# P V of the differential attention in row halves of TensorE, and the sums of both maps on TensorE throughout

### Which function is being tuned?

```python
def block(qi):                       # one block of queries
    sc = jnp.einsum('bhcqd,bhcsd->bhcqs', qi, k).astype(jnp.float32) * scale   # c = 2 maps, d = 64
    p = jax.nn.softmax(sc, axis=-1)
    diff = (p[:, :, 0] - lam * p[:, :, 1]).astype(v.dtype)
    return jnp.einsum('bhqs,bhse->bhqe', diff, v)                              # e = 128
...
ob = rms_norm(ob, subln_b[l]) * (1.0 - lambda_init)
```

### Which lines change?

- P V of part B: each matmul of 128 rows becomes two of 64 rows, on the upper and the lower half of the array. The two maps always sit on different halves: a first pair (map 0 on half e, map 1 on the other, e alternating from step to step) and a second pair with the halves exchanged. The second pair of a step is issued one step later, just ahead of the first pair of the next step, behind a wait on a semaphore for the first pair's end.
- The sums: map 0 of part B is summed by matmuls with ones as in part A, 8 matmuls of 32 columns in four steps where there were 4. VectorE's addition in each step, the f32 matmul with ones at the chunk's end, the eviction of its result and its own transfer to DRAM are gone, and so is ScalarE's wait for the addition.
- VectorE's other work in part B waits for P V of fixed steps, as in part A.

```diff
-        a = Sems(nc, es, "a_", "s p pv lb acc oc oev lev lout l8 sum8 l2 r8 rsc rb oaT L0 l0c ddx ddy dds dsq ss ssc sso c4 cln crs rso rsb obT")
...
@@ -804,20 +801,11 @@
         def at_sp_sums(sp, ch):
 
             sp.wait_ge(a.lev, ch + 1)
-            if ch < 16:
...
-            else:
-                n = ch - 16
-                sp.dma_start(out=lB_scr.ap()[n:n + 1, 512:2560].rearrange("o (j n) -> (o j) n", j=4), in_=l1c[0:128:32, :]).then_inc(a.lout, 16)
-                sp.wait_ge(a.l0c, n + 1)
-                sp.dma_start(out=lB_scr.ap()[n:n + 1, 0:512], in_=l0c[:]).then_inc(a.lout, 16)
-                sp.wait_ge(a.lout, 256 + 32 * (n + 1))
+            sp.dma_start(out=l_scr.ap()[ch:ch + 1, :].rearrange("o (j n) -> (o j) n", j=4), in_=l1c[0:128:32, :]).then_inc(a.lout, 16)
+            sp.wait_ge(a.lout, 16 * (ch + 1))
...
             pe.matmul(Sg[:, 512:1024], lhsT=kTs[sl][64:128, t * 128:(t + 1) * 128], rhs=qT_all[64:128, u, cols],
                       start=True, stop=True).then_inc(a.s, 1)
 
-        def at_pe_sum0(pe, n):
-
-            pe.wait_ge(a.acc, 64 * (n + 1))
+        def at_pe_ss(pe, n, ss_ap):
+            pe.wait_ge(a.dsq, n + 1)
             if n >= 1:
                 pe.wait_ge(a.ssc, n)
-            pe.matmul(L0_ap, lhsT=ones_f[:], rhs=accL[n % 2][:], start=True, stop=True).then_inc(a.L0, 1)
-
-        def at_pe_ss(pe, n, ss_ap):
-            pe.wait_ge(a.dsq, n + 1)
-            pe.wait_ge(a.l0c, n + 1)
             pe.matmul(ss_ap, lhsT=ones_f[:], rhs=sq[:], start=True, stop=True).then_inc(a.ss, 1)
+
+        def at_pe_half(pe, g, e, start, stop):
+
+
+            V3 = Vs[slot_of[g // 256]][:, 0:64 * 128].rearrange("p (t c) -> p t c", c=128)
+            for mp, r0 in ((0, 64 * e), (1, 64 - 64 * e)):
+                ins = pe.matmul(O_ap[:, 512 * mp:512 * mp + 512], lhsT=V3[r0:r0 + 64, g % 64, :], rhs=p_sb[g % NPB][r0:r0 + 64, 512 * mp:512 * mp + 512],
+                                start=start, stop=stop)
+            return ins
+
+        def at_pe_first(pe, g):
+            at_pe_half(pe, g, g % 2, g % 64 == 0, False).then_inc(a.half, 1)
+
+        def at_pe_second(pe, g):
+
+            pe.wait_ge(a.half, g - GB + 1)
+            at_pe_half(pe, g, 1 - g % 2, False, g % 64 == 63).then_inc(a.pv, 1)
 
         def at_pe(pe):
             after_qg(pe)
@@ -912,8 +911,6 @@
                 sl = slot_of[u]
                 P = p_sb[g % NPB]
                 st, sp_ = t == 0, t == 63
-                if n >= 1 and st:
-                    at_pe_sum0(pe, n - 1)
                 pe.wait_ge(a.p, g + 1)
                 if st and ch >= 1:
                     pe.wait_ge(a.oev, ch)
@@ -928,24 +925,21 @@
                                             rhs=P[r0:r0 + 64, 512 * mp:512 * mp + 512], start=st, stop=sp_)
                     ins.then_inc(a.pv, 1)
                 else:
-                    V3 = Vs[sl][:, 0:64 * 128].rearrange("p (t c) -> p t c", c=128)
-                    pe.matmul(O_ap[:, 0:512], lhsT=V3[:, t, :], rhs=P[:, 0:512], start=st, stop=sp_)
-                    pe.matmul(O_ap[:, 512:1024], lhsT=V3[:, t, :], rhs=P[:, 512:1024], start=st, stop=sp_).then_inc(a.pv, 1)
+                    if not st:
+                        at_pe_second(pe, g - 1)
+                    at_pe_first(pe, g)
                 if t == 3 and ch >= 1:
                     pe.wait_ge(a.lev, ch)
-                if t % 4 == 3 and u < 4:
+                if t % 4 == 3:
                     for jj in range(8):
                         c0 = 32 * (jj % 4)
                         ins = pe.matmul(LB_ap[c0:c0 + 32, :], lhsT=ones_b[:, 0:32], rhs=p_sb[(g - 3 + jj // 2) % NPB][:, 512 * (jj % 2):512 * (jj % 2) + 512],
                                         start=(t == 3 and jj < 4), stop=(sp_ and jj >= 4))
                     ins.then_inc(a.lb, 1)
-                elif t % 4 == 3:
-                    for jj in range(4):
-                        ins = pe.matmul(LB_ap[32 * jj:32 * jj + 32, :], lhsT=ones_b[:, 0:32], rhs=p_sb[(g - 3 + jj) % NPB][:, 512:1024],
-                                        start=(t == 3), stop=sp_)
-                    ins.then_inc(a.lb, 1)
+                    if sp_ and u >= 4:
+                        at_pe_second(pe, g)
                 if n >= 1 and t == B_SS:
-                    at_pe_ss(pe, n - 1, L0_ap)
+                    at_pe_ss(pe, n - 1, SS_ap)
 
         def at_act_rs(act, n):
...
                 if g >= NPB:
                     act.wait_ge(a.pv, g - NPB + 1)
                     act.wait_ge(a.lb, (g - NPB) // 4 + 1)
-                if g - NPB >= GB:
-                    act.wait_ge(a.acc, g - NPB - GB + 1)
                 act.activation(out=p_sb[g % NPB][:], in_=Sb[g % 2][:], func=AF.Exp, scale=0.125).then_inc(a.p, 1)
...
-        def at_dve_l0c(dve, n):
-            dve.wait_ge(a.L0, n + 1)
-            if n >= 1:
-                dve.wait_ge(a.lout, 256 + 32 * n)
-            dve.tensor_copy(l0c[:], L0_ap[0:1, :]).then_inc(a.l0c, 1)
-
...
-            for g in range(GB, NSTEP):
-                t, ch = g % 64, g // 64
+            for ch in range(16, 32):
                 n = ch - 16
-                P, acc = p_sb[g % NPB], accL[n % 2]
-                dve.wait_ge(a.p, g + 1)
-                if t == 0:
-                    if n >= 2:
-                        dve.wait_ge(a.L0, n - 1)
-                    dve.tensor_copy(acc[:], P[:, 0:512]).then_inc(a.acc, 1)
+                for t in range(64):
+                    if n == 0 and t == B_R8:
+                        dve.wait_ge(a.pv, 64 * ch + t)
+                        at_dve_rA(dve, 15)
+                    if n == 0 and t == B_DD[0]:
+                        dve.wait_ge(a.pv, 64 * ch + t)
+                        at_dve_oaT(dve, 15)
+                    if n >= 1 and (t in (B_R8, B_SSC, B_OB) or t in B_DD):
+                        dve.wait_ge(a.pv, 64 * ch + t)
+                        if t == B_R8:
+                            at_dve_rB(dve, n - 1)
+                        if t in B_DD:
+                            at_dve_dd(dve, n - 1, B_DD.index(t))
+                        if t == B_SSC:
+                            at_dve_ssc(dve, n - 1, SS_ap)
+                        if t == B_OB:
+                            at_dve_ob(dve, n - 1)
+                dve.wait_ge(a.pv, 64 * (ch + 1))
+                if n == 0:
+                    dve.wait_ge(a.oaT, 16)
                 else:
-                    dve.wait_ge(a.acc, g - GB)
-                    dve.tensor_tensor(out=acc[:], in0=acc[:], in1=P[:, 0:512], op=ALU.add).then_inc(a.acc, 1)
-                if n == 0 and t == B_R8:
-                    at_dve_rA(dve, 15)
-                if n == 0 and t == B_DD[0]:
-                    at_dve_oaT(dve, 15)
-                if n >= 1:
-                    if t == B_L0C:
-                        at_dve_l0c(dve, n - 1)
-                    if t == B_R8:
-                        at_dve_rB(dve, n - 1)
-                    if t in B_DD:
-                        at_dve_dd(dve, n - 1, B_DD.index(t))
-                    if t == B_SSC:
-                        at_dve_ssc(dve, n - 1, L0_ap)
-                    if t == B_OB:
-                        at_dve_ob(dve, n - 1)
-                if t == 63:
-                    dve.wait_ge(a.pv, g + 1)
-                    if n == 0:
-                        dve.wait_ge(a.oaT, 16)
-                    else:
-                        dve.wait_ge(a.ddy, n)
-                    dve.tensor_copy(o_f[:], O_ap[:]).then_inc(a.oev, 1)
-                    at_dve_lev(dve, ch)
+                    dve.wait_ge(a.ddy, n)
+                dve.tensor_copy(o_f[:], O_ap[:]).then_inc(a.oev, 1)
+                at_dve_lev(dve, ch)
...
-            if t == 0:
-                at_pe_sum0(pe, 15)
-            else:
+            if t >= 1:
```

More of the change, by code:

```diff
@@ L107, in build_program @@
     g_scr = nc.dram_tensor("g_scr", [NOWN, 2048], BF16, kind="Internal")
-    lA_scr = nc.dram_tensor("lA_scr", [16, 4 * 512], F32, kind="Internal")
-    lB_scr = nc.dram_tensor("lB_scr", [16, 5 * 512], F32, kind="Internal")
+    l_scr = nc.dram_tensor("l_scr", [32, 4 * 512], F32, kind="Internal")
     r_scr = nc.dram_tensor("r_scr", [32, 1024], F32, kind="Internal")
@@ L773, in build_program @@
         l1c = m.put("l1c", [128, 512], F32)
-        l0c = m.put("l0c", [1, 512], F32)
         sq = m.put("sq", [128, 512], F32)
@@ L777, in build_program @@
         rs_f = m.put("rs_f", [128, 512], F32)
-        accL = m.many(2, "accL", [128, 512], F32)
-        l8 = m.put("l8", [128, 5, 4], F32)
+        l8 = m.put("l8", [128, 4, 4], F32)
         r8 = m.put("r8", [128, 2, 4], F32)
@@ L784, in build_program @@
         O_ap = PS[2]
-        L0_ap, LB_ap = PS[3][:, 0:512], PS[3][:, 512:1024]
+        SS_ap, LB_ap = PS[3][:, 0:512], PS[3][:, 512:1024]
         slot_of = {0: 0, 1: 0, 2: 0, 3: 0, 4: 1, 5: 0, 6: 1, 7: 0}
@@ L788, in build_program @@
         akv = [es.enter_context(nc.semaphore(f"a_kv{i}")) for i in range(2)]
```

(30 more changed lines are left out.)

### What does the profiler show before the change?

How to read it: one execution, slowest core, us unless ns; L and a number is a source line. 1 busy time by engine, 2 the same in 40 slices (tenths; PEclk the granted TensorE clock), 3 DMA queues, 4 the chain that set the end, 5 groups by cost and what they waited for, 6 DMA issues and landing times.

```text
span 3252.6 us, 66298 instructions; the slowest of 8 cores (3233.8 to 3252.6 us)
## 1 busy us (share of the span) xinstructions
PE 2878.2 (88%) x21351; PEld 1103.1 (34%) x21568; DVE 1422.4 (44%) x2235; ACT 2394.6 (74%) x2832; POOL 228.4 (7%) x154
## 2 busy tenths in 40 slices
PE   6888999777777777777899999999999999999999
PEld 3455544322222222222222222222222234444444
DVE  3666666000000001000377777777777777312212
ACT  4556645799999999999999999999999953311111
POOL 4445400000000000000000000000000000000000
PEclk9999999999999999999999999999999999999999
DMA  7666422312211111111311200020020037413212
GB/s 173 172 185 194 156 84 105 91 22 41 44 25 34 35 21 23 27 33 22 79 28 21 63 18 11 15 63 18 11 66 12 18 115 236 147 58 127 78 39 91
DMA packets 149707, 227.73 MB, mean 70 GB/s; under 512 B 71008, under 2 KB 109024, under 8 KB 145408
## 3 DMA queue, kind: packets, MB, share of 16 engines
q1 hardware_dynamic: 122464, 160.03, 15.8%
q0 software_dynamic: 26912, 63.44, 8.8%
HBM read 207.19 MB, written 68.16 MB: 85 GB/s over the span
## 4 chain that ended last, share of the span: by engine, by line
PE 51%; ACT 30%; issue 10%; DMA 5%; DVE 3%; ACTq 1%; SPq 0%; DVEq 0%; POOL 0%; POOLq 0%
ACT p_sb L970 28%; PE ps L886 6%; PE ps L932 5%; PE ps L1429 5%; PE ps L1412 5%; PE ps L1414 5%; PE ps L933 4%; PE ps L590 3%; PE ps L882 3%; DMA xt<-x_all 3%; PE ps L927 2%; PE ps L366 2%; PE ps L365 2%; PE ps L944 1%; PE ps L1210 1%
## 5 line engine op out<-in xcount | busy, mean ns | idle before, releaser
L970 ACT ACTIVATE p_sb<-ps 128x1024 bf16<-128x1024 f32 x2048 | 1934.2, 1027 | 101.3 <-PE ps L887 29.3
L1068 DVE TENSOR_TENSOR accL<-accL,p_sb 128x512 f32<-128x512 f32 x1008 | 696.7, 691 | 239.2 <-ACT p_sb L970 213.9
L882 PE MATMUL ps<-U,kTs 64*64 64x512 bf16 x4096 | 422.5, 397 | 214.0 <-ACT p_sb L970 186.7
L927 PE MATMUL ps<-p_sb,Vs 64*64 64x512 bf16 x4096 | 415.7, 379 | 18.9 <-DVE o_f L1055 18.9
L886 PE MATMUL ps<-U,kTs 64*128 64x512 bf16 x1024 | 388.0, 379 | 21.4 <-ACT p_sb L970 14.0
L933 PE MATMUL ps<-p_sb,Vs 128*128 128x512 bf16 x1024 | 388.1, 379 | 16.8 <-issue 11.6
L887 PE MATMUL ps<-U,kTs 64*128 64x512 bf16 x1024 | 395.5, 386 | 0.0
L932 PE MATMUL ps<-p_sb,Vs 128*128 128x512 bf16 x925 | 360.3, 389 | 0.4 <-ACT p_sb L970 0.3
L882 PEld LDWEIGHTS ps<-U,kTs 64*64 64x64 bf16 x4096 | 138.8, 103 | 607.4 <-issue 606.2
L1053 DVE COPY o_f<-ps 64x1024 f32<-64x1024 f32 x16 | 19.6, 1226 | 559.3 <-PE ps L927 559.3
L886 PEld LDWEIGHTS ps<-U,kTs 64*128 64x128 bf16 x1024 | 94.6, 92 | 427.7 <-issue 427.7
(11 more groups left out here) (168 smaller groups left out, 2940.0 us busy)
## 6 DMA issues: line engine op xcount, KB each, us to landing
xt<-x_all SPq DMA_DIRECT2D x64, 512.0 KB, 6.9
r_f<-r_scr SPq DMA_DIRECT2D x32, 512.0 KB, 3.6
tab<-tab_all SPq DMA_DIRECT2D x20, 512.0 KB, 8.6
kT_scr<-U SPq DMA_DIRECT2D x16, 640.0 KB, 4.2
kTs<-kT_scr SPq DMA_DIRECT2D x5, 2048.0 KB, 7.9
Wgs<-wgate_scr POOLq DMA_DIRECT2D x10, 1024.0 KB, 6.1
Wus<-wup_scr POOLq DMA_DIRECT2D x10, 1024.0 KB, 8.3
vB_scr<-vstB SPq DMA_DIRECT2D x16, 512.0 KB, 9.1
```

Source lines behind the costliest of these rows:

```text
L882: ins = pe.matmul(Sg[k0:k0 + 64, 512 * mp:512 * mp + 512], lhsT=kTs[sl][r0:r0 + 64, t * 128 + k0:t * 128 + k0 + 64], rhs=qT_all[r0:r0 + 64 ...
L927: ins = pe.matmul(O_ap[o0:o0 + 64, 512 * mp:512 * mp + 512], lhsT=V3[r0:r0 + 64, t, 65 * mp:65 * mp + 64], rhs=P[r0:r0 + 64, 512 * mp:512 ...
L970: act.activation(out=p_sb[g % NPB][:], in_=Sb[g % 2][:], func=AF.Exp, scale=0.125).then_inc(a.p, 1)
L1068: dve.tensor_tensor(out=acc[:], in0=acc[:], in1=P[:, 0:512], op=ALU.add).then_inc(a.acc, 1)
```

### How fast was the old version?

| what | value |
|---|---|
| time before, median of the runs | 3260.34 us (lowest 3258.26 us) |
| the profiled execution's own time | 3253.68 us |
| its span, slowest core | 3252.6 us (cores 3233.8 to 3252.6 us) |
| TensorE busy | 2878.2 us, 88% |
| ScalarE busy | 2394.6 us, 74% |
| VectorE busy | 1422.4 us, 44% |

### Did it help?

Change in run time: +0.6%.

The ratio of the changed kernel to the one before is 1.006, with a 95% interval of 1.0042 to 1.0078: 3275.76, 3278.18 and 3277.51 us against 3255.53 to 3260.34 us, some 19 us more. (The median over all runs, 3352.84 us, also holds executions in which the cores of one die ran at a lower clock; the comparisons leave those out.) The forecast was 59 us less.

A forecast was written before the change was run, and what follows sets the result against it. The prediction took ScalarE's exponentials as the floor. The differential part at the grouped-query part's pace (53 us) and the chunk's end (perhaps 6 us) summed to 59 us less, so 3201 us, range 3183 to 3230.

The forecast's parts named there:

- a mean against a mean: Differential part: TensorE needs 0.80 us a step, below the exponential's 0.945, so ScalarE is the floor.
- the two numbers that mattered: Differential part, TensorE: a plain step is 3 x 0.22 = 0.66 us; eight sum matmuls cost 0.55 us in four steps.
- the 0.945 us: ScalarE, both parts: an exponential costs the same, 739.5/782 and 777.3/824, 0.945 us.
- The step borrowed from the other attention: Differential part, 1024 steps: it would run at the grouped-query part's pace, gaining 0.052 us a step, 53 us.
- A term without a price: Differential part: the f32 matmul for the squares still stops TensorE once a chunk; no size given.
- a gain that did not come: Chunk's end: one eviction in series, one f32 matmul and one last transfer less give perhaps 6 us.
- Scores and P V of one tile shape: Differential part, TensorE: with both on 64x128 tiles, each pair takes 0.22 us; 0.1 us is the shape change's price.
- The feared case: Differential part: halves don't overlap when accumulating, P V costs 4 x 0.22 us, time near 3445 us; chance of slower 0.08.

### Why was the prediction wrong?

**The main cause.** The kernel got 0.6% slower because the change made the longest step of TensorE longer while it made the mean one shorter. In a step (128 keys) TensorE writes the scores of two maps for an exponential on ScalarE and then multiplies with V (P V); in every fourth step the eight sum matmuls stand between P V and the next scores. From scores to scores that step took 1.19 us before and takes 1.32 us now: P V in halves gave back about 0.1 us, four more sum matmuls added about 0.2. ScalarE has two buffers of scores, so it runs dry in that step for 0.23 us, where it was 0.16 us before. Four steps take 4.00 us instead of 3.93, a chunk of 64 steps 66.74 us instead of 65.65, and 16 chunks make 17.4 us of the 19 lost. With the same matmuls dealt out as four in every second step, four steps took 3.82 us, no regular gap showed, and the kernel took about 3229 us, 0.8% less than before; this one edit turned the loss into a gain, so the burst of sums is the cause.

**How the wait comes about.** In the changed kernel's trace a run of exponentials starts at 2004.78 us. Three of them take 2.85 us, so that a buffer of scores is free at 2007.63. Scores elsewhere in this trace start some 0.15 us after the exponential that frees their buffer, which would be 2007.78; they start at 2008.18, when the sums are through, 0.40 us late. The next exponential can start some 0.6 us after its scores, so with scores in time it could have started at 2008.38; ScalarE itself, which starts exponentials some 0.915 us apart when it is fed, could have gone on at 2008.44. It goes on at 2008.78: 0.06 us of the delay is covered and 0.34 lost. Of these 0.23 show as idle time, since the exponential under way ends at 2008.55. The Trainium skill, TensorE: Matmul & The Clock Gate, section Step-by-step: what each phase is for, says that matmuls stay in program order and only weight loads are pulled ahead; the trace agrees, the scores start when the sums are done, 0.55 us after they began, though their buffer had been free since 2007.63.

**The step that failed: a mean against a mean.** The prediction reckoned that TensorE would need 0.80 us a step on average, below the 0.945 us of an exponential, and concluded that ScalarE would no longer wait. The mean was nearly right: a plain step that does not wait takes 0.65 us (2028.53 to 2029.18 us) and the one with sums 1.32, (3 x 0.65 + 1.32) / 4 = 0.82. The conclusion did not follow. What TensorE has to spare in the short steps cannot be put by, because scores go only into a buffer that ScalarE has read, and two buffers hold hardly any reserve: an exponential takes 1.03 us, the scores start some 0.15 us after it, the next exponential on that buffer some 0.6 us after them, 1.78 us together, against 1.83 us for two exponentials 0.915 us apart. In the kernels with one step with sums in four, a length of 1.10 us makes four steps 3.86 us, 1.19 makes 3.93, 1.32 makes 4.00 and 1.41 makes 4.09, against about 3.66 without a wait. Each length costs, the shortest too. The prediction had the two numbers that mattered, 0.66 for scores and P V and 0.55 for the sums. Added up in one step, 1.21, they already exceed the 1.19 of the kernel before, and the change of tile shape between P V and the sums adds the rest. Nor was the 0.945 us, busy time by number, what a fed exponential costs; that is the 0.915 us.

**The step borrowed from the other attention.** The prediction let the differential part run at the pace of the grouped-query part, 0.971 us a step, because that part also has eight sum matmuls in four steps. But there P V uses quarters of the array and needs one pass where halves need two (0.34 us from P V to the sums against 0.53), and its step with sums takes 1.10 us (951.15 to 952.25 us in the trace before), 0.22 less than in the changed kernel. Three rows of the grouped-query part, from the trace before:

```profile
912.90 61.00 ACT L970 ACTIVATE p_sb<-ps 128x1024 bf16<-128x1024 f32 x64 [0.90 <-PE ps L927]
...
951.80 2.11 ACT L970 ACTIVATE p_sb<-ps 128x1024 bf16<-128x1024 f32 x2
...
953.81 1.93 ACT L970 ACTIVATE p_sb<-ps 128x1024 bf16<-128x1024 f32 x2
```

All 64 exponentials of a chunk stand in one row, but that part waits too: across the step with sums two of them take 2.11 us, the next two 1.93. Four steps take 3.81 us there ((61.00 - 1.03) / 63 x 4) against 4.00 in the changed kernel: 0.19 x 16 x 16 = 49 us of the 76 between the forecast and the measured time.

**A term without a price, and a gain that did not come.** The prediction named the f32 matmul for the squares, once in a chunk, and left it out of the sum. In the changed kernel's trace the gap behind it is 1.28 us where a regular one is 0.23, some 1.05 us more, 17 us in 16 chunks:

```profile
1971.32 3.77 ACT L962 ACTIVATE p_sb<-ps 128x1024 bf16<-128x1024 f32 x4 [1.28 <-PE ps L875]
```

At the chunk's end it booked some 6 us as a gain over the grouped-query part. The other f32 matmul did go, and with it a gap of 0.94 us. But the last two P V matmuls of a chunk were put behind its last eight sums, VectorE's eviction started 1.12 us after those sums began, and ScalarE got two gaps, 0.44 and 0.76 us, where the grouped-query part has one of 0.90. With P V of the last step alone put back on the whole array, the eviction started after 0.25 us, the gaps became one of 0.55, and the kernel came to a ratio of 1.0029 against 1.0060 for the whole change.

**What was right.** Scores and P V of one tile shape follow each other 0.08 us sooner than before (0.24 us against 0.32, forecast 0.22), and the halves run side by side: the four matmuls of a step and the change of shape behind them take 0.53 us. P V in halves alone made the kernel 0.44% faster. The feared case, halves that do not overlap, did not occur. Putting map 0's sums on TensorE alone made it 1.0% slower, though it took VectorE's addition out of every step: VectorE was not what ScalarE waited for. P V in halves alone, with that addition left in, shows it from the other side: the regular gap of 0.16 us no longer showed. The prediction gave a time within 2% of before the highest chance, 0.58, and so it came, but not for its reasons: it meant a gain of 1.8%.

**Why even the dealt-out sums do not reach the 3201 us of the forecast.** A chunk then takes 63.89 us against 62.0 in the grouped-query part (64 steps at 800/826 us): 16 x 1.9 = 30 us. Four steps are alike in both, 3.82 and 3.81 us. The trace of the dealt-out sums shows a gap of 1.02 us at the f32 matmul for the squares, and around a chunk's end gaps of 0.28, 0.76 and 0.22 us against one of 0.90 in the grouped-query part.

**What stays open.** In the changed kernel some gaps are 0.40 us instead of 0.23; in those groups P V starts 0.40 us after the scores instead of 0.23 (2010.87 to 2011.27 us), 0.45 us after VectorE's next piece of work began (2010.82 us); in another such group P V starts at 2023.44 us and VectorE's piece at 2022.99, the same distance. No run tells why.

### What carries over to other kernels?

When an in-order engine feeds another through n buffers, compare the longest stretch between two of its deliveries, not its mean, with the pace of the other engine. How much of a late delivery is covered follows from one round of a buffer: from the start of its use to its release, to the next delivery into it, to its next use. What this round leaves of n times the pace is the reserve; here it was about 0.05 us of 1.83. Read these times from the timeline. Work that can be issued anywhere, such as sums, is dealt out in pieces that keep the longest stretch short before anything is done about its amount. A stage without visible gaps can still run late, where the records of neighbouring instructions overlap: compare the distance of their starts with that of two that are fed in time. And before the pace of another stage is borrowed, add up the longest step of both.

### What did the runs show of the hardware?

- A change of tile shape on TensorE costs about 0.1 us between matmuls of 512 columns: 0.32 us from scores on 64x128 tiles to P V on the whole array, 0.22 to 0.24 where both have one shape. The Trainium skill, TensorEngine Tiling (Array Packing), section Key Properties, says that changing the tiling mode drains the engine; the traces show this price, and not whether it is a drain.
- Matmuls that accumulate on the two row halves of the array, each into its own 512 columns of the accumulator, ran side by side: a plain step of scores and P V took 0.65 us in halves against 0.86 with P V on the whole array.
- Exponentials of 128x1024 last about 1.03 us each in the records, but two in a row take 1.94 us and four 3.77: they overlap, and fed in time they start some 0.915 us apart. 36 in one row took 34.36 us, 0.954 each, because some of them were fed late by less than the overlap.
- From the end of an exponential to the start of the scores that go into its buffer passed some 0.15 us, and from the start of these scores to the exponential that reads them at least 0.6 us.
